# Low halves of the weights: split on GpSimd instead of VectorE

## What was changed

The splits of the low halves move from DVE to GpSimd, apart from one group per layer (`pg` for the second half of the columns, four pieces), which stays on DVE. GpSimd does all four pieces of a group at the step at which ACT rounds them (before, DVE did two at the first step of a group and two at a later one), the first group of layer 0 right after the small weights, and the first group of the next layer after the last gather of the layer. The two engines count finished splits on two semaphores. In the list of steps `texp` moves behind `wq 2,0`, `wq 2,1` and `wq 3,0`.

```diff
@@ -122,7 +122,7 @@
     s += [("out", 0, 0), ("out", 0, 1), ("out", 1, 0), ("ln1", 0), ("out", 1, 1), ("ln1", 1)]
     s += [("pp", 0, 0), ("pp", 1, 0), ("h1T", 0, 0), ("h1T", 0, 1), ("pp", 0, 1), ("h1T", 1, 0), ("h1T", 1, 1), ("pp", 1, 1)]
     s += [("wq", u, p) for u in range(2) for p in range(2)] + [("sc", b, g) for g in range(2) for b in range(2)]
-    s += [("select",), ("texp",), ("wq", 2, 0), ("wq", 2, 1), ("wq", 3, 0), ("wq", 3, 1)]
+    s += [("select",), ("wq", 2, 0), ("wq", 2, 1), ("wq", 3, 0), ("texp",), ("wq", 3, 1)]
     s += [("sc", b, g) for g in range(2, 4) for b in range(2)]
     s += [("pg", c, b) for c in range(2) for b in range(2)]
     s += [("experts", 0), ("ln2", 0), ("experts", 1), ("ln2", 1)]
@@ -179,22 +179,8 @@
     return at
 
 
-def lo_splits():
-
-    order = [i for i, g in enumerate(GROUPS) if g[1]]
-    at = {}
-    for a, b in zip(order, order[1:]):
-        st = GROUPS[a][0]
-        early, late = st[0], st[len(st) // 2]
-        if st[0] == ("out", 1, 0):
-            early = late = ("out", 1, 1)
-        at.setdefault(early, []).extend([(b, 0), (b, 1)])
-        at.setdefault(late, []).extend([(b, 2), (b, 3)])
-    return at
-
-
 SPLIT_AT = splits()
-LO_SPLIT_AT = lo_splits()
+DVE_SPLIT = GROUP_OF["pg", 1, 0]
 
 
 def build(nc, x, weights, params, lnrows, consts, experts, out):
@@ -336,7 +322,7 @@
         params_in, ln_in = sem("params_in"), sem("ln_in")
         piece_in = [sem(f"piece_in{i}") for i in range(RAWS)]
         piece_used, w_hi_ready = sem("piece_used"), sem("w_hi_ready")
-        w_lo_ready = sem("w_lo_ready")
+        w_lo_ready, w_lo_dve_ready = sem("w_lo_ready"), sem("w_lo_dve_ready")
         act_hi_ready, small_hi_ready, small_lo_ready = (sem(n) for n in ("act_hi_ready", "small_hi_ready", "small_lo_ready"))
         bank_filled = [sem(f"bank_filled{i}") for i in range(NBANK)]
         bank_drained = [sem(f"bank_drained{i}") for i in range(NBANK)]
@@ -391,7 +377,11 @@
 
         def lo_ready(L, piece):
 
-            return w_lo_ready, split_number(L, piece) + 1
+            by_dve = [p for p in SPLIT_PIECES if p[0] == DVE_SPLIT]
+            by_pool = [p for p in SPLIT_PIECES if p[0] != DVE_SPLIT]
+            if piece in by_dve:
+                return w_lo_dve_ready, L * len(by_dve) + by_dve.index(piece) + 1
+            return w_lo_ready, L * len(by_pool) + by_pool.index(piece) + 1
 
         def split_at(L, step):
 
@@ -448,13 +438,23 @@
             pool.dma_start(lnr[:, :], lnrows[0, 0]).then_inc(ln_in, 16)
             pool.sem_inc(row_used, RING)
 
+            def split_lo(L, piece):
+                n, s = split_number(L, piece), raw_slot(L, piece)
+                pool.wait_ge(w_hi_ready, n + 1)
+                nc.gpsimd.tensor_tensor(w_lo[:, s, :], raw[:, s, :], w_hi[:, n % HIS, :].bitcast(F32), ALU.subtract).then_inc(w_lo_ready, 1)
+
             for L in range(DEPTH):
                 for step in STEPS:
                     kind = step[0]
+                    if SPLIT_AT.get(step) != DVE_SPLIT:
+                        for piece in split_at(L, step):
+                            split_lo(*piece)
                     if step == ("hT", 0, 0):
                         pool.wait_ge(small_hi_ready, L + 1)
                         nc.gpsimd.tensor_tensor(w_small[:, 1, :], par[:, Q_WS:Q_WS + KT * 16], w_small[:, 0, :].bitcast(F32), ALU.subtract).then_inc(small_lo_ready, 1)
                         if L == 0:
+                            for piece in first_group(0):
+                                split_lo(*piece)
                             pool.wait_ge(consts_in, 16)
                     if kind == "y" and step[2] < LEVELS - 1:
                         _, b, l = step
@@ -489,6 +489,8 @@
                             pool.wait_ge(*filled(L, ("pp", 1, 1)))
                             pool.dma_start(par[:, :], params[L + 1]).then_inc(params_in, 16)
                     if kind == "ln2" and step[1] == 1 and L + 1 < DEPTH:
+                        for piece in first_group(L + 1):
+                            split_lo(*piece)
                         pool.wait_ge(h2_ready, NB * (L + 1))
                         pool.dma_start(lnr[:, :], lnrows[L + 1, 0]).then_inc(ln_in, 16)
 
@@ -1097,19 +1099,14 @@
             def split_lo(L, piece):
                 n, s = split_number(L, piece), raw_slot(L, piece)
                 dve.wait_ge(w_hi_ready, n + 1)
-                TT(w_lo[:, s, :], raw[:, s, :], w_hi[:, n % HIS, :].bitcast(F32), ALU.subtract).then_inc(w_lo_ready, 1)
+                TT(w_lo[:, s, :], raw[:, s, :], w_hi[:, n % HIS, :].bitcast(F32), ALU.subtract).then_inc(w_lo_dve_ready, 1)
 
             dve.sem_inc(diag_ready, 1)
             for L in range(DEPTH):
                 for step in STEPS:
                     kind = step[0]
-                    for piece in LO_SPLIT_AT.get(step, ()):
-                        split_lo(L, piece)
-                    if L == 0 and step == ("smallT",):
-                        for piece in first_group(0):
-                            split_lo(*piece)
-                    if step == ("ln2", 1):
-                        for piece in first_group(L + 1):
+                    if SPLIT_AT.get(step) == DVE_SPLIT:
+                        for piece in split_at(L, step):
                             split_lo(*piece)
                     if kind == "softplus":
 
```

## The program it belongs to

```python
def reference(x, p, w_in, ..., ln2_g, ln2_b):
    h = x
    for i in range(DEPTH):                      # DEPTH = 2
        mix = token_mixer(h, w_in[i], ...)      # attention, pooling, gated DeltaNet, merged by gates, @ w_out
        h = layer_norm(DEEPNORM_ALPHA * h + mix, ln1_g[i], ln1_b[i])
        ffn = peer_ffn(h, peer_wq[i], peer_k1[i], peer_k2[i], peer_u[i], peer_v[i])
        ple = jax.nn.sigmoid(h @ ple_gate[i]) * (p[i] @ ple_proj[i])
        h = layer_norm(DEEPNORM_ALPHA * h + ffn + ple, ln2_g[i], ln2_b[i])
    return h
```

## The kernel as it stood

| what | value |
|---|---|
| time, median of 3 runs | 2329.95 us (2328.01 to 2331.74) |
| profiled execution, its own time | 2328.01 us |
| span of its profile | 2326.1 us, granted clock 0.927 of full speed |
| busy over the span | PE 80%, DVE 67%, POOL 29%, ACT 28% |
| mixer half of a layer with the projections after it | 0 to about 450 us, and about 1150 to 1600 us |
| expert half | about 450 to 1150 us, and 1600 us to the end |
| 205 to 300 us | PE 95.00 us busy, DVE 44.69, ACT 44.17, POOL 0.00 |
| ACT begins the rounding of one group after the other | at 208.61, 220.56, 232.67 us |

### Profiler output for the unedited kernel

The page is one execution under the profiler, slowest core; times in us unless marked ns, Lnnn a source line. Parts: engine busy times, 40 slices in busy tenths (PEclk is TensorE's granted clock), DMA queues, the critical chain, the costliest instruction groups (busy, mean ns, idle before and its releaser), DMA issues.

```text
span 2326.1 us, 27487 instructions
## 1 busy us (share of the span) xinstructions
PE 1858.8 (80%) x7040; PEld 1100.3 (47%) x7040; DVE 1564.9 (67%) x3930; ACT 648.0 (28%) x1249; POOL 682.8 (29%) x604
## 2 busy tenths in 40 slices
PE   8999998876777677677799999897767767767776
PEld 7978777622222222222288787695222222222222
DVE  5753556576777777777667445656777777767765
ACT  5734444211111111111247244442111111111111
POOL 0010000245445444444300100003444444454442
PEclk9999999999899899889899999999989989998997
DMA  6413445898998998998744034457899899989986
GB/s 249 145 37 101 136 142 168 312 390 349 390 392 351 389 394 354 390 387 367 289 150 131 29 126 130 152 172 285 349 384 390 354 383 388 382 355 385 378 354 278
DMA packets 105481, 656.23 MB, mean 282 GB/s; under 512 B 11712, under 2 KB 11840, under 8 KB 39232
## 3 DMA queue, kind: packets, MB, share of 16 engines
q0 software_dynamic: 74592, 542.36, 56.9%
q1 hardware_dynamic: 30816, 112.91, 14.8%
HBM read 654.17 MB, written 1.05 MB: 282 GB/s over the span
## 4 chain that ended last, share of the span: by engine, by line
PE 41%; DMA 23%; DVE 15%; issue 13%; ACT 5%; POOL 1%; DVEq 1%; POOLq 0%; ACTq 0%; SPq 0%
DMA arena<-experts_dram,stage 22%; PE acc L565 12%; PE psum L520 7%; PE psum L522 7%; PE psum L521 7%; DVE arena L1193 3%; DVE arena L1227 2%; ACT L884 2%; DVE arena L1202 1%; DVE raw_r L1100 1%; DVE arena L1063 1%; ACT w_hi L830 1%; DVE arena L1065 1%; POOL arena L485 1%; DMA hidden<-experts_dram,stage 1%
## 5 line engine op out<-in xcount | busy, mean ns | idle before, releaser
L565 PE MATMUL acc<-arena 128*128 128x512 f32 x1536 | 793.4, 657 | 359.1 <-DVE arena L1202 357.4
L565 PEld LDWEIGHTS acc<-arena 128*128 128x128 f32 x1536 | 297.2, 208 | 855.7 <-issue 855.4
L1193 DVE CUSTOM_DVE_ANT_0 arena<-arena,h 128x1024 f32<-128x1024 f32 x384 | 470.7, 1226 | 208.0 <-DMA arena<-experts_dram,stage 203.2
L485 POOL DMA_INDIRECT arena<-experts_dram,stage x384 | 453.8, 1182 | 246.3 <-PE acc L565 137.1
L880 ACT ACTIVATE gel<-dots 128x1 f32<-128x1 f32 x512 | 103.8, 203 | 1075.8 <-DVE dots L1193 1075.2
L1100 DVE TENSOR_TENSOR raw_r<-raw,w_hi 128x1024 fp32r<-128x1024 f32 x200 | 236.6, 1222 | 145.8 <-ACT w_hi L830 144.6
L565 PE MATMUL acc<-hidden,arena 128*128 128x512 f32 x512 | 241.6, 604 | 35.5 <-DVE arena L1202 33.7
L1202 DVE TENSOR_SCALAR arena<-cst,gel,wst 128x128 f32<-128x128 f32 x512 | 182.5, 364 | 96.4 <-ACT gel L880 23.5
L830 ACT ACTIVATE w_hi<-raw 128x1024 fp32r<-128x1024 f32 x200 | 203.0, 1053 | 125.0 <-DMA raw<-weights_dram 96.3
L482 POOL COPY stage<-idxu 128x8 uint32 x64 | 43.6, 681 | 553.9 <-PE acc L565 431.5
L485 POOL DMA_INDIRECT hidden<-experts_dram,stage x128 | 160.7, 1255 | 101.4 <-PE acc L565 42.9
(11 more groups left out here) (245 smaller groups left out, 2087.2 us busy)
## 6 DMA issues: line engine op xcount, KB each, us to landing
raw<-weights_dram SPq DMA_DIRECT2D x208, 512.0 KB, 3.4
arena<-experts_dram,stage POOLq DMA_INDIRECT x384, 8.7
lnr<-lnrows_dram POOLq DMA_DIRECT2D x4, 1024.0 KB, 5.2
hidden<-experts_dram,stage POOLq DMA_INDIRECT x128, 10.9
cst<-consts_dram SPq DMA_DIRECT2D x1, 1640.0 KB, 15.2
par<-params_dram POOLq DMA_DIRECT2D x2, 616.0 KB, 8.2
h<-x_dram SPq DMA_DIRECT2D x2, 512.0 KB, 5.1
out_dram<-h SPq DMA_DIRECT2D x2, 512.0 KB, 3.7
```

The lines of the kernel that those rows point to most:

```text
L485: nc.gpsimd.indirect_dma_start(slots[i % RING][:, :], None, experts[:, :], bass.IndirectOffsetOnAxis(stage[:, i:i + 1], 0)).then_inc(slot_ ...
L565: last = mm(acc[:, c * 512:(c + 1) * 512], diag[:, i % 4, :], slots[i % RING][:, D + c * 512:D + (c + 1) * 512], start=False, stop=ends)
L1193: nc.vector.tensor_tensor_reduce(slots[s][:, 0:D], slots[s][:, 0:D], h[:, b, :], 1.0, 0.0, ALU.mult, ALU.add, dots[:, i:i + 1]).then_inc(d ...
```

## A guess before measuring

The prediction took TensorE to set the mixer's pace, with savings only where DVE splits stand in the chain of waits: 2 x 3.2 + 3.4 - 1.1 = 8.7 us less than 2329.95, so 2321 us, between 2312 and 2328.

## On the chip

New time over old: 1.0145, so slower.

The changed kernel takes 2364.10 us (median of 4 runs, 2360.47 to 2367.25) against 2328.98 us before (4 runs, 2327.84 to 2331.74): a ratio of 1.0145 with a 95% interval of 1.0131 to 1.016. It is 1.45% or about 35 us slower, where 9 us less were forecast.

What follows compares the result with a forecast made beforehand.

Steps and rivals of the forecast that it cites:

- a freed DVE shortens nothing: Mixer half, where TensorE sets the pace: freeing DVE there saves nothing, as long as GpSimd delivers low halves in time.
- the exposed first split: Only the very first split on GpSimd is exposed, costing 1.1 us.
- 3.4 had been forecast as a gain: Before ln2 of the first layer's second block, three DVE splits hold 3.41 us, counted as 3.4 us saved.
- three at which DVE's splits stand on the chain of waits: ln1 of each layer, 4.54 us each, and before ln2 of the first layer's second block, 3.41 us.
- TensorE's pace from 205 to 300 us: In the mixer half TensorE sets the pace, busy for 95.00 of the 95 us from 205 to 300 us.
- The mechanism at `ln1`: Between the two layer norms of ln1 in each layer, DVE makes four splits, 4.54 us each time.
- 3.2 us per layer: At ln1, what is left as gain of each 4.54 us after 1.32 us turn into a wait for ACT.
- ACT's table load: At ln1, ACT loads a table for 1.28 us until 354.49; DVE, ready at 353.17, waits 1.32 us.
- The estimate of 2.35 us for a split on GpSimd: A 128x1024 split on GpSimd, from a line through two smaller operations: about 2.35 us, against 1.22 on DVE.
- GpSimd keeps up with TensorE: TensorE takes a new group of four splits about every 12 us; four on GpSimd take 9.4.
- The moved exponential: The moved exponential, like the splits staying on DVE, touches only waits with slack.
- The rival that the prediction named: GpSimd time proportional to columns: splits of 3.7 us, 34 us of waits, about 2355 us; 0.09 for slower overall.

## Looking back

### Why the prediction was wrong

**The main cause.** A split on GpSimd holds up the DVE instruction beside it, and in the changed kernel those instructions lay on the path: convolutions, level masks, layer-norm products and one expert dot product. 56 such subtractions set beside the kernel before, whose results no product uses, made it 3.63% slower; that shows the mechanism but not the size, as 41.5 us of it are TensorE's waits for splits that DVE still made there. Undoing the move where DVE's SBUF work lies on the path removed the whole loss of 1.45%: with eight groups of each layer, around the convolutions and level masks, back on DVE 1.02% came back, with the first group of the second layer 0.59%, and with both a ratio of 1.0001 (0.9989 to 1.0013) was left, with 124 of 200 splits still on GpSimd.

**The step that failed** was that a freed DVE shortens nothing, and the move costs nothing, as long as GpSimd delivers in time. The sum had terms for the splits that left DVE and for the exposed first split, and none for what a split on GpSimd does to the DVE instructions beside it; it took their durations from the kernel before. They did not hold. In the first layer's mixer the convolution went from 15.9 + 3.7 to 21.9 + 13.7 us, and the second of the three level-mask products took 2.77 us on average, where it took 0.69 before. The mixer became 12.6 us longer in the first layer and 14.6 in the second. At the end of the first layer one dot product took 10.35 us instead of 1.21; that half lost 9.3 us, where 3.4 had been forecast as a gain.

The Trainium skill has this mechanism: "SBUF — State Buffer", section "SBUF: two separate sides", says that VectorE and GpSimd share one pair of SBUF ports as an exclusive lock held for a whole instruction, and its section "Who interferes with whom" names a VectorE instruction with two SBUF inputs beside a GpSimd one that reads SBUF. The trace agrees: two convolution instructions ended 0.16 and 0.29 us after the split beside them ended, and 128x512 products with one operand in PSUM kept 683 to 688 ns on average. Applied to the operands of the DVE work in the stretches where the splits were to go, it would have given the sum a cost.

**The places on the path** were misread as well. The forecast found three at which DVE's splits stand on the chain of waits, 12.5 us in all. The chain of the kernel before has seven more, another 18.2 us, in the convolutions of both mixers and behind those of the second (start us, length us):

```profile
39.81 2.27 DVE raw_r L1100 x2
...
55.74 2.27 DVE raw_r L1100 x2
...
72.71 2.27 DVE raw_r L1100 x2
...
1253.56 4.54 DVE raw_r L1100 x4
```

The forecast read TensorE's pace from 205 to 300 us and took it for the whole mixer half; in the convolutions, up to about 78 us, DVE held the path. The splits left the chain there, and the convolution took their place: over both layers it grew on the chain from 38.3 to 69.5 us. What these places would have given back with nothing beside the convolutions, no run shows.

**The mechanism at `ln1`** was right in what it saw, that four splits of 4.54 us stood between two layer norms on the path, and wrong in what was left of it. 3.2 us per layer were forecast as gain; in the changed kernel the stretch from the last residual ahead of `ln1` to its end took 19.54 us against 19.64 in the first layer and 19.29 against 19.63 in the second. The forecast charged 1.32 us to a wait for ACT's table load; in the first layer DVE's wait for ACT grew by 0.27, from 1.79 to 2.06 us. What took the saving back was the hold-up again (timeline of DVE in the changed kernel):

```profile
362.20 3.26 DVE L1093 TENSOR_TENSOR h<-arena,lnr 128x1024 f32<-128x1024 f32 x1
...
369.87 2.96 DVE L1089 TENSOR_SCALAR arena<-arena,mv,rstd 128x1024 f32<-128x1024 f32 x1 [2.06 <-ACT rstd L824]
```

These two took 1.22 and 0.81 us in the kernel before: 4.2 us of the 4.54 came back at once. With the eight early groups of each layer and the first group of the second back on DVE, and the `ln1` splits still on GpSimd, it was two products of 3.27 and 3.25 us instead of 1.22, 4.1 us.

**What held.** The estimate of 2.35 us for a split on GpSimd was good: median 2.405 us, minimum 2.336, mean 2.47. So was, in the main, the claim that GpSimd keeps up with TensorE. The waits of PE for a low half after the change (us in total, times, longest us):

```profile
PE psum L522 <- POOL raw_r L444: 10.6, 3, 4.6
```

The kernel before has no such wait, but these three are not GpSimd's lateness alone. Each of the three splits began 0.08 us after the end of ACT's rounding of its piece, and ACT came to that rounding behind an activation that had waited 8.57, 10.27 and 10.34 us for the lengthened convolution, where it waited 3.28, 6.14 and 6.31 us before. No split of GpSimd stands on the chain of waits. The 1.1 us charged for the exposed first split don't show: PE's first wait for a split comes at 57 us, three groups later. The moved exponential did nothing that can be seen: from the end of the first `ln1` to the first weighted expert row it takes 88.5 us before (362.80 to 451.32) and 89.1 after (375.34 to 464.42). The rival that the prediction named, splits of 3.7 us on GpSimd, did not happen; that its 2355 us lie nearer to the result is chance.

Open stays why the long dot product waited for four GpSimd instructions while convolution instructions alternated with them one by one; no run was made on that.

### What to carry to other kernels

Before moving elementwise work from DVE to GpSimd, list the DVE instructions that will run beside it, with their inputs and where these lie. Here those with two tensor inputs in SBUF, and the larger `TENSOR_SCALAR` ones (128x256, 128x1024), ended only after the GpSimd split in which they began, and such instructions must be counted as standing still. Those with an operand in PSUM, and reductions with one input, kept their time: 128x512 reductions took 675 to 686 ns, inside splits and away from them. Move such work only into stretches in which that DVE work is off the path; here 124 splits, most of them of the gate, branch, output and query groups, stayed on GpSimd without loss, and without gain: TensorE was busy for 95.00 of the 95 us from 205 to 300 us before the change, and at `ln1` the hold-up took the saving back. A DVE busy time that falls by less than the work taken away (110 us where 234 left) is the first sign of it in a profile.

### What the runs showed of the hardware

- The holding up goes both ways: with subtractions added on GpSimd beside the splits that DVE makes in the kernel before, four of them took 13.40 us instead of about 9.45, and the four DVE splits 11.21 instead of 4.62.
- A DVE instruction can lose to a row of GpSimd instructions, not only to one. In the changed kernel a dot product took 10.35 us beside four splits, and with the eight early groups of each layer back on DVE 10.79 us, though by the records it began 0.47 us ahead of the first split (1138.67 and 1139.14 us). The page "SBUF — State Buffer" of the Trainium skill says that whichever starts first gets the ports for the whole instruction; by these records the first starter lost. They don't settle the order: GpSimd's starts are rough in them, and a gather instruction ran on GpSimd from 1138.17 to 1139.11 us, although the other 511 dot products of that run, about half of them beside such gathers, took at most 1.29 us. The length of 10 us is certain.
- `TENSOR_SCALAR` with one tensor operand in SBUF stood still as well: 0.35 us became up to 2.49 us.
